# Unread products between weight pieces, and a copy and a subtraction dealt out anew, in a diffusion layer on eight cores

**Profiler page.** How to read it: one execution, slowest core, us unless ns; L and a number is a source line. 1 busy time by engine, 2 the same in 40 slices (tenths; PEclk the granted TensorE clock), 3 DMA queues, 4 the chain that set the end, 5 groups by cost and what they waited for, 6 DMA issues and landing times.

```text
span 345.8 us, 5033 instructions; the slowest of 8 cores (340.5 to 345.8 us)
## 1 busy us (share of the span) xinstructions
PE 313.7 (91%) x1964; PEld 270.4 (78%) x1964; DVE 225.4 (65%) x330; ACT 192.6 (56%) x269; POOL 146.4 (42%) x106
## 2 busy tenths in 40 slices
PE   7379899999969999999999999999999799899692
PEld 6149878889848878789888898898888789687492
DVE  0135888848996936965654657555369569774975
ACT  3127775927359837465747656746363733846523
POOL 1000300564605655853255415513541687089900
PEclk9656999999989999999999999999999989999998
DMA  7999799960829479864662773655634969282901
GB/s 209 326 325 310 230 279 322 290 245 1 293 76 268 156 260 311 295 207 148 175 250 92 245 211 127 208 214 176 213 128 133 344 201 272 118 258 116 354 4 61
DMA packets 11768, 73.04 MB, mean 211 GB/s; under 512 B 1568, under 2 KB 1696, under 8 KB 3552
## 3 DMA queue, kind: packets, MB, share of 16 engines
q1 hardware_dynamic: 11600, 72.18, 63.8%
q0 software_dynamic: 144, 0.52, 0.7%
HBM read 72.18 MB, written 0.52 MB: 210 GB/s over the span
## 4 chain that ended last, share of the span: by engine, by line
PE 67%; DVE 14%; DMA 10%; ACT 3%; issue 3%; POOL 2%; SPq 1%; DVEq 0%; ACTq 0%
DMA wraw<-in_xk 8%; PE psW L260 8%; PE psW L262 7%; PE psW L261 7%; PE psT L1349 7%; PE psW L1419 4%; DVE wlo L580 3%; PE psS L1598 2%; PE psS L1597 2%; PE psS L1596 2%; PE psS L1599 2%; PE psS L1595 2%; DMA wraw<-in_stream 2%; PE psO L262 2%; PE psO L261 2%
## 5 line engine op out<-in xcount | busy, mean ns | idle before, releaser
L580 POOL TENSOR_TENSOR wlo<-wraw,whi 128x512 fp32r<-128x512 f32 x96 | 137.2, 1461 | 129.8 <-ACT whi L676 129.8
L676 ACT ACTIVATE whi<-wraw 128x2048 fp32r<-128x2048 f32 x41 | 78.3, 1915 | 10.2 <-DMA wraw<-in_stream 9.4
L580 DVE TENSOR_TENSOR wlo<-wraw,whi 128x2048 fp32r<-128x2048 f32 x17 | 41.6, 2450 | 19.3 <-ACT whi L676 19.3
L933 DVE TENSOR_TENSOR ptL<-psT,ptH 128x512 fp32r<-128x512 f32 (+1 forms) x48 | 27.2, 593 | 22.9 <-ACT ptH L676 22.9
L260 PE MATMUL psW<-whi,hTH 128*128 128x512 f32 (+1 forms) x88 | 35.4, 403 | 3.1 <-POOL wlo L580 1.9
L676 ACT ACTIVATE ptH<-psT 128x512 fp32r<-128x512 f32 (+1 forms) x48 | 23.5, 525 | 23.5 <-PE psT L1349 23.5
L262 PE MATMUL psW<-whi,hTL 128*128 128x512 f32 (+1 forms) x88 | 34.0, 387 | 0.0
L261 PE MATMUL psW<-wlo,hTH 128*128 128x512 f32 (+1 forms) x88 | 34.0, 386 | 0.0
L1180 DVE TENSOR_REDUCE nmax<-psS 128x1 f32<-128x1280 f32 x16 | 23.8, 1488 | 13.1 <-PE psS L1599 13.1
L829 ACT ACTIVATE E<-psS,nmax 128x1280 f32<-128x1280 f32 x16 | 21.3, 1331 | 12.2 <-DVE nmax L1180 12.1
L1349 PE MATMUL psT<-ident,E 128*128 128x128 f32 x160 | 23.1, 276 | 1.5 <-DVE ptL L933 1.5
(11 more groups left out here) (246 smaller groups left out, 753.2 us busy)
## 6 DMA issues: line engine op xcount, KB each, us to landing
wraw<-in_stream SPq DMA_DIRECT2D x58, 1024.0 KB, 6.8
wraw<-in_xk SPq DMA_DIRECT2D x5, 1024.0 KB, 16.3
row<-in_rows SPq DMA_DIRECT2D x6, 256.0 KB, 8.6
wv<-in_wv SPq DMA_DIRECT2D x1, 1024.0 KB, 11.3
wkv<-in_wkv SPq DMA_DIRECT2D x1, 768.0 KB, 11.3
win<-in_win POOLq DMA_DIRECT2D x1, 512.0 KB, 6.6
gate<-in_gate_b SPq DMA_DIRECT2D x1, 512.0 KB, 10.7
xo<-in_xk SPq DMA_DIRECT2D x1, 512.0 KB, 7.0
```

The costliest lines, as they stand in the source:

```text
L580: last = engine.tensor_tensor(lo(p)[:, cols], raw(p)[:, cols], hi(p)[:, cols].bitcast(F32), ALU.subtract)
L676: return nc.scalar.activation(out, x, ACT.Copy, scale=scale)
L933: return tt(out, x, h.bitcast(F32), ALU.subtract)
```

**Starting point.**

| what | before |
|---|---|
| median of 3 runs (lowest to highest) | 347.11 us (346.83 to 347.36) |
| the profiled execution: its own time | 347.52 us |
| its span on the slowest core (all cores 340.5 to 345.8) | 345.8 us |
| busy: TensorE, VectorE, ScalarE, GpSimd | 91%, 65%, 56%, 42% of the span |
| chain that ended last: TensorE, VectorE, DMA, ScalarE, GpSimd | 67%, 14%, 10%, 3%, 2% |
| granted TensorE clock, mean of the eight cores | 0.956 to 0.967 |

**Computes.**

```python
shift, scale, gate = ada_params(c, ada_w[l], ada_b[l])           # SiLU(c) @ W_ada + b
hx = rms_norm(x, norm_g[l]) * (1.0 + scale[:, None]) + shift[:, None]
ux, gpx, qax, kvax, gmx, mpx, mmx = split_in(hx @ w_in[l])       # context tokens likewise
q = (rms_norm(q_a, q_norm_g) @ w_qb)                             # q_nope and q_rope of 16 heads
c_kv, k_rope = kv_a[..., :KV_LORA], kv_a[..., KV_LORA:]
kv = rms_norm(c_kv, kv_norm_g) @ w_kvb
s = q_nope @ k_nope + apply_rope(q_rope) @ apply_rope(k_rope)    # per head, 128 queries x 1,280 keys
p = softmax(s * scale)
attn = p @ v
x = x + gate[:, None] * merge_branches(...)                      # pooling branch, gates, output weights
```

**Change tried.** After each of the four scale pieces' products TensorE makes 8, 10, 8 and 6 further products of ones, which nothing reads. The four copies of `qnope` out of PSUM move from VectorE to ScalarE and get a semaphore of their own, `qn_free`, so the waits on `t_free` count without them. GpSimd makes `ctokL` by five subtractions of two tiles each in place of one of ten.

```diff
+WARM_BETWEEN = (8, 10, 8, 6)
...
+        def t_freed(n):
+            return n + 1 - sum(1 for u in T_USES[:n + 1] if u[0] == "qn")
...
             pool.wait_ge(ctokH_rdy, 1)
-            nc.gpsimd.tensor_tensor(ctokL[:], cn[:], ctokH[:].bitcast(F32), ALU.subtract).then_inc(ctokL_rdy, 1)
+            for t in range(0, NKT, 2):
+                last = nc.gpsimd.tensor_tensor(ctokL[:, t:t + 2, :], cn[:, t:t + 2, :],
+                                               ctokH[:, t:t + 2, :].bitcast(F32), ALU.subtract)
+            last.then_inc(ctokL_rdy, 1)
...
             high(("u", 1))
+            def query(n):
+                act.wait_ge(t_ps, T_AT["qn", n] + 1)
+                copy(qnope[:, 4 * n:4 * n + 4, :], psT[T_AT["qn", n] % 2][:].rearrange("p (a n) -> p a n", n=P)
+                     ).then_inc(qn_free, 1)
+            query(0)
             act.wait_ge(kv_rdy, 1)
             nc.scalar.activation(lsq[:], kv[:, :, 0:KVL], ACT.Square).then_inc(lsq_rdy, 1)
+            query(1)
             act.wait_ge(lss_rdy, 1)
             nc.scalar.activation(lrms[:], lss[:], ACT.Sqrt, scale=1.0 / KVL, bias=eps[:, 0:1]).then_inc(lrms_rdy, 1)
             act.wait_ge(cn_rdy, 1)
             copy(ctokH[:], cn[:]).then_inc(ctokH_rdy, 1)
+            query(2)
+            query(3)
             for u in range(L_KR):
                 latents_out(u)
...
-            def query(n):
-                dve.wait_ge(t_ps, T_AT["qn", n] + 1)
-                nc.vector.tensor_copy(qnope[:, 4 * n:4 * n + 4, :],
-                                      psT[T_AT["qn", n] % 2][:].rearrange("p (a n) -> p a n", n=P)).then_inc(t_free, 1)
...
-            query(0)
             dve.wait_ge(lsq_rdy, 1)
             nc.vector.tensor_reduce(lss[:], lsq[:], AX_X, ALU.add).then_inc(lss_rdy, 1)
-            query(1)
...
             branch_in(0)
-            query(2)
             first, second = kv[:, 0:XT, KVL:KVL + RH], kv[:, 0:XT, KVL + RH:KVW]
...
             settle(tt(rtmp[:, 3], first, kcs[:, 1], ALU.mult))
-            query(3)
...
+            def warm(n):
+                for _ in range(n):
+                    mm(psT[1][:, 0:P], ones[:].to_broadcast([P, P]), ones[:].to_broadcast([P, P]), start=True,
+                       stop=True)
             pe.wait_ge(ones_rdy, 1)
-            for _ in range(WARM_UP):
-                mm(psT[1][:, 0:P], ones[:].to_broadcast([P, P]), ones[:].to_broadcast([P, P]), start=True, stop=True)
+            warm(WARM_UP)
             for m in range(4):
                 ada(m)
+                warm(WARM_BETWEEN[m])
```

More of the change, by code:

```diff
@@ L444, in build_program @@
         t_free = sem("t_free")
+        qn_free = sem("qn_free")
         win_ps = sem("win_ps")
@@ L1360, in t_bank @@
                 if n >= 2:
-                    before = n - 4 if n - 2 in T_ELSEWHERE else n - 2
-                    pe.wait_ge(t_free, before + 1)
+                    old = n - 4 if n - 2 in T_ELSEWHERE else n - 2
+                    if old < T_PT and T_USES[old][0] == "qn":
+                        pe.wait_ge(qn_free, T_USES[old][1] + 1)
+                    else:
+                        pe.wait_ge(t_free, t_freed(old))
                 return psT[n % 2]
@@ L1458, in windowed @@
                 if n in (6, 7):
-                    pe.wait_ge(t_free, T_AT["q2", n - 4] + 1)
+                    pe.wait_ge(t_free, t_freed(T_AT["q2", n - 4]))
                 ps = window_bank(n)
@@ L1567, in _ @@
                 ps = l_bank(L_Q + n)
-                pe.wait_ge(t_free, T_AT["qn", n] + 1)
+                pe.wait_ge(qn_free, n + 1)
                 for i in range(4):
@@ L1591, in scores @@
                     pe.wait_ge(l_dve, l_dve_count(L_END - 1))
-                    pe.wait_ge(t_free, T_AT["q2", HEADS // 4 - 1] + 1)
+                    pe.wait_ge(t_free, t_freed(T_AT["q2", HEADS // 4 - 1]))
                 for c0, c1 in S_CHUNKS:
@@ L1615, in values @@
             def values(pair):
-                pe.wait_ge(t_free, T_PT + 6 * (pair + 1))
+                pe.wait_ge(t_free, t_freed(T_PT + 6 * (pair + 1) - 1))
                 if pair:
```

**After the run.** Faster: a run takes 0.55% less time than it did.

The ratio of the changed kernel's time to that of the kernel before is 0.9945, with a 95% interval from 0.9919 to 0.9971 (20 executions of each). That is a gain of 1.9 us, from 1.0 to 2.8, where 3.9 us had been forecast. The ratios, and the mean spans given further down, leave disturbed executions out; the medians, 346.51 us after and 348.96 us before, do not.

The account below looks back on a forecast made before the run. TensorE and the transfers it releases bound the kernel up to about 42 us, VectorE between 88 and 110 us. 347.1 - 2 - 2 = 343.1 us; predicted 343.2 us, range 341.2 to 345.4 us.

Parts of the forecast that it names:

- the second part: Between 88 and 110 us, in the latents' tail: five subtractions and copies moved to ScalarE shorten VectorE's chain, 2 us together.
- I count 2 us: TensorE's work from 24.84 to about 32 us: unread products hold the clock, shrinking it by 2 us.
- the fourth token piece's transfer could be released earlier: TensorE waits for this transfer at 49.75 us; released 2 us earlier, it should keep the gain to about 67 us.
- should cost little: Between the scale pieces: the unread products go into gaps that wait for transfers, so they add little time.
- its way to a slower kernel: Products at half speed delay every turn 1 to 2 us, copies and GpSimd's parts delay the tail: 348.5 us; slower 0.05.
- the 1 to 2 us forecast: Rotary products in the latents' tail: five GpSimd parts let VectorE in between, returning 1 to 2 of 2.8 us held.
- 1.2 us had been counted for the two among the rotary products: Latents' tail: two of the four copies, about 0.6 us each, leave VectorE's chain for ScalarE.
- That the gain lasts: Behind 115 us nothing changes and weights are released by use, so most of the gain should last.

**Why the prediction was half right.**

The forecast was 2 us from the unread products of ones and 2 us from the new dealing of copies and subtractions, 343.2 us in all. The measured gain is 1.9 us (a ratio of 0.9945, from 0.9919 to 0.9971), and all of it belongs to the second part: copies and five subtractions alone gave 0.9937 (0.9903 to 0.9972), the products of ones alone 1.0066 (1.0016 to 1.0115), a loss.

**The step that failed** was "I count 2 us" for TensorE's work from 24.84 us, where it turns the first token tiles, to about 32 us, at full clock in place of half (7.2 us by these numbers, not the 7.5 that it gave). It took that TensorE's busy time was what ended the stretch, since TensorE had no gap in it at half clock. But the next tiles' data, the second token piece, lands at 32.0 us on the mean of the cores (31.9 on the core that the forecast was read from), in the kernel before as in the changed one. At half clock TensorE came to it 0.8 us after that on the mean of the cores (at 32.75 us on that core). The full clock could therefore bring about 0.8 us there, and a wait for the rest. This is the main cause of the missing half.

With 20, 6 and 6 products behind the last three scale pieces in place of 10, 8 and 6, the clock was held on six of eight cores in the profiled execution, and TensorE waited for that piece; the cores' spans, on the mean of all executions counted, came out at 340.9 us against 341.7 us without any products, 0.7 us less (95% interval 0.2 to 1.3). When the second token piece was issued ahead of the first shift piece and landed at 27 to 28 us, the same products shortened the spans from 341.4 to 339.9 us, 1.5 us less (1.0 to 1.9), and brought the product of the shift with the key weights, TensorE's first work behind nine of the ten key tiles, from 67.5 to 65.6 us, nearly the 2 us that had been forecast. The forecast also said how the gain would go on: the fourth token piece's transfer could be released earlier. That was right, but it hung on the second piece: it was issued at 42.1 us before and 42.5 us with the change, and earlier, at 39.0 us, only when the second piece was early and the clock was held. The time to landing of the second piece, 19.5 us for its issue at 12.39 us, stood in the trace of before, and the forecast did not use it. A full engine is only the bound if what comes next is already there.

The Trainium skill, "TensorE: Matmul & The Clock Gate", section "Terms", prices the penalty of the low clock as the time spent in it times the share of pulses left out. By that, the 20 us at half clock before, from about 12 to 32 us, would be worth 10 us as an estimate; no run here agrees: holding the clock shortened the spans by 0.7 us, and by 1.5 us with the second token piece early.

**That the products "should cost little"** was wrong as well, and it is why the change did not get even the 0.7 us. They were meant to fill waits, but on the slowest core the ten products behind the second scale piece ended 2.48 us before the third landed, the clock fell (on six of the eight cores in all), and the eight products behind the third piece then took 3.76 us. The fourth piece was used at 23.05 us, and the first token turns came at 26.97 us, against 20.36 and 24.84 us on the slowest core of before. The forecast had this as its way to a slower kernel. In the whole change the wait for the second token piece hid it: the spans are 341.6 us with these products and 341.7 us without. With the products alone the first turns came as late as 30 us on two cores, past what that wait hides.

**The second part was right in mechanism and about right in size.** Of 50.8 us from the product of the shift with the key weights to the first maximum of the scores 48.3 were left, 2.5 us less for 2 forecast. A rotary product that had been held to 3.17 us behind GpSimd's one subtraction of 3.08 us became products of 0.95 us between five shorter ones. The five subtractions bring 1.5 us of the 2.5, within the 1 to 2 us forecast, and the copies 1.0 us. The mean spans of all executions put it at 1.2 us for the five subtractions alone and 1.1 us more with the copies, each with an uncertainty of some 0.6 us. The Trainium skill, "SBUF — State Buffer", section "Who interferes with whom", says that a VectorE instruction with two SBUF inputs contends with a GpSimd instruction that reads SBUF, and that the lock between them is exclusive; the trace agrees (3.17 us for 0.41 us of work behind a 3.08 us subtraction, 0.95 us behind its fifths), and VectorE's copy out of PSUM kept its 0.69 us beside GpSimd's five parts.

Two things about the sizes were luck. Of the five parts' 1.5 us only 0.6 us are VectorE's chain, of which 1 to 2 us had been forecast; 0.9 us are TensorE's clock in the tail, told below. And the copies gained little by their own length (1.2 us had been counted for the two among the rotary products, and the stretch from the normed latents to the last rotary key took 5.9 us without them, 6.1 with): 0.7 us of their 1.0 came from VectorE's product of the normed latents, which without a copy ahead of it starts 0.07 us earlier, just ahead of a GpSimd subtraction, and is no longer held by it.

That the gain lasts was right: 2.4 us earlier at the first maximum, 2.0 us at the last instruction, on the mean of the cores.

**What to carry to other kernels.**

Before you price a faster clock or a faster engine, look up when the data of its next piece of work lands; the gain ends there, however full the engine was. Unread work that is meant to fill waits has to be sized for the case that the clock falls all the same, because it then takes nearly twice as long (eight products 3.76 us, against 2.05 us at full clock) and stands in front of real work. Where VectorE's chain is the path and GpSimd reads SBUF beside it, cut GpSimd's instruction into parts: it gets slower in total (4.46 us for 3.08), and the path gets shorter. Look also at which of two such instructions starts first: a start 0.07 us earlier was worth 0.7 us here.

**What the runs showed of the hardware that had not been expected.**

A wait of TensorE in the middle of the kernel cost more than its own length. In the kernel before, TensorE waited 2.18 us on three cores and 2.65 us on five for a bank that VectorE frees near 98 us, behind its held products; on five of the eight cores (one of the three, four of the five) the granted clock then fell to half, with a mean of 0.57 over 100 to 104 us on the slowest. From VectorE's low part of the rotary keys to the first maximum of the scores these five cores took 20.2 to 20.3 us, and the three whose clock stayed up 18.7 us. With GpSimd's subtraction in five parts, alone or with the copies, that wait was shorter (1.56 to 2.02 us alone, 1.3 us with the copies), the clock stayed at 1.00 on all eight cores of the profiled executions, and this stretch took 18.7 to 18.8 us on the mean.

The same program kept the clock on some cores and lost it on others: with 8, 10, 8 and 6 products in the whole change it fell on six cores, whose waits before the third scale piece were 2.2 to 3.7 us, and stayed on two, whose waits were 0.96 and 1.35 us. With the products alone it stayed on a core that waited 2.12 us and fell on one that waited 1.75 us, so the wait's length does not settle it.

Two instructions that start nearly together are decided by very little. VectorE's product of the normed latents and a GpSimd subtraction of a weight piece start within 0.1 us of each other. In the three kernels with the copies on VectorE the product was held on 13 of 24 cores (2.62 to 2.64 us for 1.49), and on the other 11 GpSimd's subtraction took 2.6 us for 1.26. With the copies on ScalarE, where the product starts 0.07 us earlier, it was held on none of 40.
